# The samples' recurrence chunk inside the prompt's block, interleaved with early output-projection units

**Profiler page.** How to read it: one execution, slowest core, us unless ns; L and a number is a source line. 1 busy time by engine, 2 the same in 40 slices (tenths; PEclk the granted TensorE clock), 3 DMA queues, 4 the chain that set the end, 5 groups by cost and what they waited for, 6 DMA issues and landing times. The chain is left out here.

```text
span 2314.5 us, 51218 instructions
## 1 busy us (share of the span) xinstructions
PE 2145.7 (93%) x20986; PEld 1980.4 (86%) x20986; DVE 1332.4 (58%) x2648; ACT 663.8 (29%) x1349; POOL 118.0 (5%) x194
## 2 busy tenths in 40 slices
PE   7999999998979788878999999999999999999997
PEld 6999777776768688766899878989999999999997
DVE  6356556554455455643762264456666666666676
ACT  5120244443342445421131242221221111221121
POOL 0000100005300111110000000000000000000000
PEclk9999999998979999988999999999999999999998
DMA  4111100006632000013012251021111111111012
GB/s 158 46 46 46 40 12 6 12 1 177 168 104 89 26 4 4 4 24 130 24 55 74 73 209 65 19 71 46 46 56 46 38 46 46 47 55 46 29 52 76
DMA packets 81829, 134.03 MB, mean 58 GB/s; under 512 B 27185, under 2 KB 57778, under 8 KB 81490
## 3 DMA queue, kind: packets, MB, share of 16 engines
q1 hardware_dynamic: 70482, 119.22, 15.9%
q0 software_dynamic: 4224, 8.13, 1.3%
q10 hardware_dynamic: 6912, 3.54, 0.6%
HBM read 121.58 MB, written 9.29 MB: 57 GB/s over the span
## 5 line engine op out<-in xcount | busy, mean ns | idle before, releaser
L280 PE MATMUL psum<-high,ff_up 128*128 128x352 f32 x2112 | 516.9, 326 | 5.1 <-DVE ff_u L2941 2.9
L280 PEld LDWEIGHTS psum<-high,ff_up 128*128 128x128 f32 x2112 | 370.4, 189 | 6.8 <-DVE ff_u L2941 3.8
L280 PE MATMUL psum<-low,ff_up 128*128 128x352 f32 x1056 | 341.2, 323 | 0.0
L443 PE MATMUL psum<-h_high,pj_part 128*128 128x352 f32 x960 | 242.4, 330 | 14.7 <-DVE h_low L550 14.6
L280 PE MATMUL psum<-hid,ff_down 128*128 128x352 f32 x1440 | 234.4, 324 | 0.8 <-DVE x L2986 0.8
L280 PEld LDWEIGHTS psum<-hid,ff_down 128*128 128x128 f32 x1440 | 232.8, 188 | 1.1 <-DVE x L2986 1.1
L280 PEld LDWEIGHTS psum<-low,ff_up 128*128 128x128 f32 x1056 | 199.5, 189 | 0.0
L2986 DVE TENSOR_TENSOR x<-x,psum 128x352 f32<-128x352 f32 x264 | 136.4, 521 | 105.5 <-PE psum L280 105.3
L443 PEld LDWEIGHTS psum<-h_high,pj_part 128*128 128x128 f32 x960 | 172.0, 191 | 20.3 <-issue 10.4
L2831 ACT ACTIVATE ff_up<-ff_slot 128x1024 fp32r<-128x1024 f32 x46 | 48.3, 1050 | 390.9 <-PE psum L280 384.7
L443 PE MATMUL psum<-h_low,pj_part 128*128 128x352 f32 x480 | 157.4, 328 | 0.0
(11 more groups left out here) (437 smaller groups left out, 4225.0 us busy)
## 6 DMA issues: line engine op xcount, KB each, us to landing
ff_slot<-in_w_up SPq DMA_DIRECT2D x44, 512.0 KB, 3.6
ff_slot<-in_w_down SPq DMA_DIRECT2D x22, 512.0 KB, 3.6
pj_slot<-in_w_in SPq DMA_DIRECT2D x20, 512.0 KB, 3.5
mk_slot<-in_w_mkv SPq DMA_DIRECT2D x16, 512.0 KB, 3.9
mz_k<-in_memk SPq DMA_DIRECT2D x8, 1024.0 KB, 5.6
mz_v<-in_memv SPq DMA_DIRECT2D x8, 1024.0 KB, 8.3
ms_keys<-in_lat SPq DMA_DIRECT2D x56, 128.0 KB, 2.7
ms_keys<-in_lat POOLq DMA_DIRECT2D x48, 128.0 KB, 3.0
```

Of the source, the lines that this page charges most:

```text
L280: mm = pe.matmul(ps, w(a, kk), rhs(b, kk), start=(kk == 0 and n == 0), stop=(kk == nk - 1 and n == 2))
L443: mm = pe.matmul(ps, part[:, j, a, kk * P:(kk + 1) * P], third((H, L)[b][:, kk, :], n), start=(kk == 0 and i == 0), stop=(kk == DK - 1 and ...
```

**Timings so far.**

| | us |
|---|---|
| median of the timed runs | 2317.71 |
| the profiled execution | 2316.11 |
| its span in the profile | 2314.5 |
| TensorE busy | 2145.7 |
| VectorE busy | 1332.4 |
| ScalarE busy | 663.8 |
| mean granted TensorE clock | 0.972 |

**Reference program.**

```python
def step(S, inp):                                   # RWKV recurrence, 8 heads of 64
    r_t, d_t, k_t, v_t, kk_t, a_t = inp
    sa = -jnp.einsum('bhvk,bhk->bhv', S, kk_t)
    S = (S * d_t[:, :, None, :] + sa[..., None] * (kk_t * a_t)[:, :, None, :]
         + v_t[..., None] * k_t[:, :, None, :])
    return S, jnp.einsum('bhvk,bhk->bhv', S, r_t)
...
mean = jnp.mean(out, axis=-1, keepdims=True)        # per head
var = jnp.mean(jnp.square(out - mean), axis=-1, keepdims=True)
y = ((out - mean) * lax.rsqrt(var + LNX_EPS)).reshape(B, T, RW_WIDTH)
y = y * lnx_g + lnx_b
y = (y + bonus) * g
...
x = x + jnp.concatenate([o_rw, o_mla], axis=-1) @ w_o
x = x + memory_attn(rmsnorm(x, g_mem_q), mem_k, mem_v, w_mq, w_mo)
```

**Modification.** The samples' chunk becomes a seventeenth turn of the prompt's block: its products are issued ahead of the solution of chunk 15. Its head pairs are handled two at a time. Between their steps, TensorE computes 8 of the 12 head means (those of the first two thirds of the tokens) and units 0 to 8 of the output projection, with weights, residual and states loaded in the same block, and VectorE does the subtractions and additions that belong to them. The samples' second block is gone. The output stage starts at unit 9; it keeps 4 means, one unit behind every second mean and behind each variance, and in the finish steps one unit in three steps of four (`f % 4 < 3`) instead of one in each; three units no longer stand between the last finish and the units that need the result. Buffers that alternated inside one tile are tiles of their own, and the residual stream lies where the recurrence's inputs were.

```diff
+EARLY, SPLIT = 3, 4
...
+        w_in, x_in = [k.sem(f"rc_w{j}") for j in range(EARLY + 1)], [k.sem(f"rc_x{j}") for j in range(EARLY)]
+        x, wpart = k.x, k.o_part
...
+        PT, PS, PF = (PV[0], PV[1], PV[0], PV[1]), (PX[0], PX[1], PX[0], PX[1]), (PU[0], PU[1])
+        fills = [("mean", m) for m in range(4)] + [("unit", i) for i in range(4)] + [("mean", 4)] + \
+                [("unit", i) for i in range(4, 8)] + [("mean", 5), ("unit", 8), ("mean", 6), ("mean", 7)]
...
+        def samples(pe, solution, outputs):
+            KR, A4, W, tm, MV, WT = KR_[0], A4_[0], W_[0], tm_[0], MV_t[0], WT_t[0]
+            count = [0]
+
+            def fill(n=1):
+                for _ in range(n):
+                    f = count[0]
+                    kind, i = fills[f]
+                    bank = PF[f % 2]
+                    if f < 2:
+                        pe.wait_ge(S["o_taken"], 2 * (G + 1))
+                    else:
+                        pe.wait_ge(S["f_taken"], f - 1)
+                    if kind == "mean":
+                        pe.matmul(bank[:, 0:C3], k.mask("headones"), Y(*divmod(i, 2)), start=True, stop=True).then_inc(S["f_made"], 1)
+                    else:
+                        s, n_ = divmod(i, 3)
+                        if i == 0:
+                            pe.wait_ge(S["m_own"], 4 * NCH)
+                        if n_ == 0:
+                            pe.wait_ge(S["w_low"], s + 1)
+                        products(pe, bank[:, 0:C3], lambda a, kk_: wpart[:, s, a, kk_ * P:(kk_ + 1) * P],
+                                 lambda a, kk_: third((mla_high, mla_low)[a][:, kk_, :], n_), 4, S["f_made"])
+                    count[0] += 1
+
+            def old_part(p):
...
+                mm.then_inc(S["ut_made"], 1)
+
+            def turned_solution(p):
+                pe.wait_ge(S["ut_taken"], p + 1)
+                if p < 2:
+                    pe.wait_ge(S["wt_taken"], 2 * G + p + 1)
+                else:
+                    pe.wait_ge(S["sx_taken"], p - 1)
+                for i, h in enumerate(HALF):
+                    mm = pe.matmul(PY[p % 2][h, at(0)], S1[h, p, :], ident[i], start=True, stop=True)
+                mm.then_inc(S["sx_made"], 1)
+
+            def new_outputs(p):
+                pe.wait_ge(S["sx_taken"], p + 1)
...
+                mm.then_inc(S["new_o"], 1)
+
+            def new_states(p):
+                pe.wait_ge(S["ex"], 2 * (p + 1))
+                if p >= 2:
+                    pe.wait_ge(S["sum"], p - 1)
...
+                mm.then_inc(S["ns_made"], 1)
+
+            pe_products(pe, G)
+            solution(NCH - 1)
+            pe_first_level(pe, G, 2)
+            outputs(NCH - 1)
+            pe_levels(pe, G, 2)
+            fill(2)
+            pe_turned(pe, G, 2)
+            fill(2)
+            pe.wait_ge(S["sb_in"], 128)
+            for p in (0, 2):
+                old_part(p)
+                old_part(p + 1)
+                fill(2 if p else 1)
+                turned_solution(p)
+                turned_solution(p + 1)
+                fill()
+                new_outputs(p)
+                new_states(p)
+                fill()
+                new_outputs(p + 1)
+                new_states(p + 1)
+                fill()
+            fill(len(fills) - count[0])
+
+        def act_samples(act):
+
+            def rounded(s):
+                act.wait_ge(w_in[s], 16)
+                act.activation(wpart[:, s, 0], wslot[:, s], ACT.Copy).then_inc(S["w_high"], 1)
+            act_common(act, G, 0, False, 2, lambda: (act.wait_ge(S["o_made"], 2 * NCH), rounded(0)))
+            for p in range(4):
+                act.wait_ge(S["sx_made"], p + 1)
+                act.activation(SA[:, p, :], PY[p % 2][:, at(0)], ACT.Copy).then_inc(S["sx_taken"], 1)
+                if p % 2:
+                    rounded(p // 2 + 1)
+            rounded(3)
+
+        def dve_samples(dve):
+            tm, ex = tm_[0], ex_[0]
+            count = [0]
+
+            def rest(s):
+                dve.wait_ge(S["w_high"], s + 1)
+                dve.tensor_tensor(wpart[:, s, 1], wslot[:, s], wpart[:, s, 0].bitcast(F32), ALU.subtract).then_inc(S["w_low"], 1)
+
+            def fill(n=1):
+                for _ in range(n):
+                    f = count[0]
+                    kind, i = fills[f]
+                    dve.wait_ge(S["f_made"], f + 1)
+                    if kind == "mean":
+                        y = Y(*divmod(i, 2))
+                        dve.scalar_tensor_tensor(y, PF[f % 2][:, 0:C3], -1.0 / HD, y, ALU.mult, ALU.add).then_inc(S["f_taken"], 1)
+                    else:
+                        s, n_ = divmod(i, 3)
+                        if n_ == 0:
+                            dve.wait_ge(x_in[s], 16)
+                        xs = third(x[:, s, :], n_)
+                        dve.tensor_tensor(xs, xs, PF[f % 2][:, 0:C3], ALU.add).then_inc(S["f_taken"], 1)
+                    count[0] += 1
+
+            def negated(p):
+                dve.wait_ge(S["ut_made"], p + 1)
+                dve.tensor_scalar(S1[:, p, :], PT[p][:, at(0)], -1.0, None, ALU.mult).then_inc(S["ut_taken"], 1)
+
+            def by_batch(p):
+                dve.wait_ge(S["sx_taken"], p + 1)
+                if p >= 2:
+                    dve.wait_ge(S["ns_made"], p - 1)
+                for j, v in enumerate((SA[:, p, :], tm[:, p, 2, :])):
+                    dve.tensor_tensor(EX[:, p % 2, j], v.unsqueeze(1).broadcast_to([P, NB, CH]),
+                                      bm[:, :].unsqueeze(2).broadcast_to([P, NB, CH]), ALU.mult).then_inc(S["ex"], 1)
+
+            def new_output(p):
...
+            dve_masks(dve, G, 0, 1)
+            dve_solution(dve, NCH - 1)
+            dve_state(dve, NCH - 1)
+            dve_levels(dve, G, 0, False, 2)
+            fill(4)
+            rest(0)
+            dve.wait_ge(S["bm"], 16)
+            for p in (0, 2):
+                negated(p)
+                negated(p + 1)
+                fill(2 if p else 1)
+                by_batch(p)
+                by_batch(p + 1)
+                rest(p // 2 + 1)
+                fill()
+                new_output(p)
+                new_state(p)
+                fill()
+                new_output(p + 1)
+                new_state(p + 1)
+                fill()
+            rest(3)
+            fill(len(fills) - count[0])
...
+                sp.wait_ge(S["bd"], 5 * (NCH + 1))
+                weights(0)
+                for p in range(4):
+                    for j, h in enumerate(HALF):
+                        sp.dma_start(SB[h, p, :, :], io["s0"][:, 2 * p + j].rearrange("b k v -> k b v")).then_inc(S["sb_in"], 16)
+                residual(0)
+                weights(1)
+                residual(1)
+                weights(2)
+                residual(2)
+                weights(3)
...
+                for p in range(4):
+                    pool.wait_ge(S["ns_done"], p + 1)
+                    for j, h in enumerate(HALF):
+                        pool.dma_start(io["o_rwkv_s"][:, 2 * p + j].rearrange("b k v -> k b v"), SB[h, p, :, :])\
+                            .then_inc(k.new_out, 16)
...
                     pe_levels(pe, c_, LEVELS)
-                solution(NCH - 1)
-                outputs(NCH - 1)
+                    pe_turned(pe, c_, LEVELS)
+                samples(pe, solution, outputs)
...
-                dve_solution(dve, NCH - 1)
-                dve_state(dve, NCH - 1)
...
-        with nc.Block() as block:
...
-            @block.tensor
-            def _(pe):
-                pe_products(pe, G)
-                pe_first_level(pe, G, 2)
-                pe_levels(pe, G, 2)
-                pe.wait_ge(S["sb_in"], 128)
-                for p in range(4):
...
+                dve_samples(dve)
...
+                left = iter(range(U0, units))
                 for q in range(G):
-                    means(q)
-                    unit(q)
-                unit(4)
+                    mean(q)
+                    if q % 2:
+                        unit(next(left))
                 for q in range(G):
                     variances(q)
-                    unit(5 + q)
+                    unit(next(left))
                 for f in range(3 * G):
                     finish(f)
-                    unit(9 + f)
-                for i in range(9 + 3 * G, units // 2 + 3):
-                    unit(i)
+                    if f % 4 < 3:
+                        unit(next(left))
+                for i in range(units // 2, units // 2 + 3):
+                    unit(next(left))
                 pe.wait_ge(S["done"], 3 * G)
-                for i in range(units // 2 + 3, units):
+                for i in left:
                     unit(i)
...
-                centred(0)
-                rest(0)
-                rest(1)
-                centred(1)
-                add(0)
-                centred(2)
-                add(1)
-                centred(3)
-                add(2)
```

(158 more changed lines are left out.)

136 lines of the change are left out of this document (33 added, 103 removed).

**Predicted.** TensorE was taken to bound the stretch, badly used through waits and a low clock. Idle time 10 us plus clock 12 us minus finish steps 3 us gave 19 us gained: 2299 us, 2291 to 2308 us in eight cases of ten.

**Effect.** The kernel now needs 1.1% less time.

| | before | after |
|---|---|---|
| median, us | 2318.41 (2317.53 to 2322.15, 4 runs) | 2289.69 (2287.33 to 2297.73, 4 runs) |
| ratio | | 0.9888, 95% interval 0.9868 to 0.9908 |
| profiled execution / its span, us | 2316.11 / 2314.5 | 2297.73 / 2296.1 |
| mean granted clock | 0.972 | 0.973 |

The change gained 28.7 us by the medians and 26.0 us by the ratio, with an interval of 21.3 to 30.6 us. The profiled execution of the kernel after is its slowest, and only 18.4 us shorter than the one before; so the profiles are compared over the stretch that the change touches.

What follows compares the result with a forecast made beforehand.

Steps and rivals of the forecast that it cites:

- The low clock of the samples' work and of the first means: Samples' work, 36 us at clock near 0.73, would take about 26 us at full clock; with the means' start, 12 us gained.
- 2.5 us for the means' start: Start of the output stage's means, at clock 0.74 before: 2.5 us more gained from the clock.
- its 10 us: Samples' work: some 36 us at a mean clock near 0.73 would take about 26 us at full clock.
- The first boundary: Block boundary between the prompt's block and the samples' products: TensorE's 4.56 us wait there is removed wholly.
- the remaining boundary: Boundary ahead of the output stage, a 7.18 us wait before: 4.6 us of idleness kept there.
- dependencies of the last prompt chunk: Last prompt chunk: 3.5 us of the about 18 us of idleness kept for its dependencies.
- The finish steps, with fewer units between: Finish steps: TensorE's filler runs out and it waits for VectorE, again ahead of the first units needing the result; 3 us lost.
- 10 - 3 = 7 us forecast: Touched stretch: 10 us of idle time gained, less 3 us lost in and behind the finish steps.
- where 18 us were put: TensorE's idleness at both boundaries and in the pairs' small waits: about 18 us, of which 10 us gained.
- The way it could have ended slower: Samples' stretch: clock stays low despite filling, moved work at half speed, gains 7, pays 22: 2333 us; slower by over 0.2%: 0.04.

Runs made afterwards that it cites:

- the two kernels with the old blocks: The kernel before, 2318.41 us, and the kernel before with only its alternating buffers split into tiles of their own, 2318.67 us, ratio 0.9999.

**Why the prediction was right in its causes and too small in its sum.**

The main cause: in the 200 us between the last prompt chunk and the memory attention, TensorE was idle for 14.0 us less, and the same work kept it busy for 11.5 us less, as little of it ran at the low clock any more. Merging the samples' chunk into the prompt's block without any filling took 14.3 us off that stretch (2306.3 us in all), 7.8 us of it idle and 6.4 us busy time; filling without merging took 17.2 us off (2303.0 us), 8.0 us idle and 8.9 us busy; both together 25.5 us, and 23.8 us in a second profile. They overlap: either one mends part of the waits and part of the low clock.

The forecast was 19 us gained, 2299 us, with a range from 2291 us. The medians were 2289.7 us in the first series, just below the range, and 2298.0 us in a second. Point by point:

- *The low clock of the samples' work and of the first means costs 12 us, and dense filling cures it.* Right in the main: busy time fell by 11.5 us. With the merge and no filling the granted clock read 0.62 and 0.80 in the pairs' steps; with the filling it was 1.00 in four profiles of five, and 0.96 in a second profile of the kernel after, with a fall to half for some 3 us. One part of the 12 us, 2.5 us for the means' start, did not come: the clock was 0.96 over 36.9 us of means and variances before and 0.93 over 23.0 us after, which by an estimate from these shares cost 1.5 us and 1.6 us. The samples' work gave more than its 10 us, so it is partly luck that the term came out. Not every fall had waits ahead of it: in the merge without filling the clock fell once more with a single wait of 0.16 us in the 17 us ahead. In the kernels without filling, thin work with nothing dense between it stood ahead of the falls; how much the waits add is not shown, and why the clock fell once in spite of the filling stays open. The Trainium skill, "TensorE: Matmul & The Clock Gate", section "HAM oscillation — how this bites in real kernels", tells of a kernel in which a wait for DMA behind each short group of matmuls throttles TensorE anew before the next group. The trace before shows the same repetition, 1.00 and 0.50 in turn in the pairs and 0.71 in the mean, but its waits there were for VectorE and ScalarE and 0.5 us at most.
- *The first boundary goes, 4.56 us.* Right. With the boundary put back and the filling kept, the wait was 4.70 us again, and the clock 0.90 for 7.6 us behind it.
- *4.6 us are kept for the remaining boundary.* Too much: 1.9 us were left. The next stage did not begin until GpSimd had issued the stores of the last states. In the five profiles where this issue came last, the stage began 3.8 to 4.0 us behind its end (1063.65 to 1067.69 us before), and TensorE was idle for that and for what came ahead of it. The change has two units and three means behind the last new states, 5.7 us of work, and TensorE works while the states go out. With pairs one at a time and two means there, the wait was 5.6 us; with a unit and three means 2.8 us. The forecast kept 4.6 us without asking what sets the length of this wait.
- *3.5 us are lost on dependencies of the last prompt chunk.* Too much: 1.3 us ahead of the first mean, and 0.5 us in two small waits.
- *The finish steps, with fewer units between, cost 3 us.* Mis-sized: TensorE stayed busy for 42.60 us of 42.60 there, and VectorE for 37.20. The stretch shrank by 12.0 us for six units fewer, worth 6 x 1.94 = 11.6 us, so nothing was lost. Behind it one wait of 0.7 us is new, and that stretch is 1.2 us longer. VectorE's 34.11 us of 40 before was near the limit but not over it.

The step that failed is the size of the idle time: 10 - 3 = 7 us forecast and 14.0 us measured. Of the 7 us between them, 1.0 us is idle time that was there (19.0 us ahead of the units on the recurrence's half, where 18 us were put), 3.8 us is what was kept (4.3 us instead of 8.1), and 2.3 us is the cost behind (0.7 us instead of 3). The 28.7 us of the first medians are not explained in full: the stretch gives 25.5 us of them. The prompt's sixteen chunks, which the change leaves alone, took 239.6 to 247.3 us in eight profiles with no pattern, and the kernel after had medians of 2289.7 us in one series and 2298.0 us in another, 28.7 and 22.0 us below the kernel before beside them. That the forecast of 2299 us lies so near the second is luck: its sum was 6.5 us short of the stretch.

*The way it could have ended slower*, a low clock in spite of the filling, did not come, but for those 3 us. Once units stand between the steps, taking two head pairs at a time is not a cause that could be seen: with one pair at a time and enough work behind the last, the stretch was 176.2 us, like the 174.8 and 176.5 us of the change. Without units it may be what removed the pairs' waits, 2.8 us before and 0.2 us in the merge without filling; it was not tried by itself. One thing is open: behind the output stage the two kernels with the old blocks took 1103.5 and 1103.7 us, the six others 1105.0 to 1107.6 us. So 1.3 to 4.1 us of the gain may be given back there; why was not tried.

**What to carry to other kernels.**

Thin steps that wait for each other cost twice on TensorE here, once in waits and once in a low granted clock. Independent dense work between them mended most of both; merging the stages alone mended about half of either. Price a boundary between stages by what its slowest engine still has to send, and put independent work behind the last producer of that data. Before crediting a few microseconds to a change, read the length of the touched stretch in two profiles: here it repeated within 2 us, where medians of the same kernel in two series lay 8 us apart.

**What the runs showed of the hardware.**

- The profile's busy share does not tell the clock. In the merge without filling, TensorE was busy for 8.51 us of 9.30, and the granted clock was 0.62. Ahead of this fall it had waited for 1.5 and 0.2 us, and then ran loads of 64 columns with matmuls of 4. The clock came back to 1.00 at 1033.7 us and fell to 0.50 again at about 1040.5 us, with TensorE busy for 5.84 us of the 6 us ahead (1034 to 1040 us). In the pairs before, TensorE was busy for 26.55 us of 29.30 at a mean clock of 0.71. In a second profile of the kernel after it was 0.50 from 1049.5 to 1052.6 us, with TensorE busy all the time from 1044 us on.
- The next stage started slowly behind a wait of only 1.9 us. After it the clock of the kernel after was 0.70 in these 5.7 us, and a unit there took 3.7 us (1069.89 to 1073.6 us) instead of 1.94. A second profile shows the same wait, up to 1072.3 us, and a clock of 0.50 from 1074 to 1076 us. The row of the first:

```profile
1068.80:1074.50 5.70, 5.61 (x19) 4.91 (x20) 1.65 (x3) 2.69 (x3) 0.00 (x0) 0.70 0.68 188
```

- The low clock nearly halves the speed of the matmuls in it: four matmul instructions of 64x512 took 1.95 us in the pairs before, at a clock of 0.50 (1.2 GHz), and 1.05 us after, at 1.00 (2.4 GHz), for the same work.
